# Attention products of two pairs of heads issued together at every second pair

## The diff under test

On TensorE, `attend` ran once at each pair, for the pair before. Now it runs at odd pairs only, for the two pairs before (at pair 1 for pair 0 alone), between the next scores and the turning; the last one stays behind the loop. VectorE divides at the same places, two pairs in a row, and at odd pairs it inverts the sums after these divisions instead of first. No instruction is added or taken away, and buffers and waits stay as they are.

```diff
                 for i in range(pairs):
                     if i + 1 < pairs:
                         scores(i + 1)
-                    if i > 0:
-                        attend(i - 1)
+                    if i % 2 == 1:
+                        for j in range(max(i - 2, 0), i):
+                            attend(j)
                     turn_probs(i)
                     h = half_after(l, i)
...
                 for i in range(pairs):
-                    invert_sums(i)
+                    if i % 2 == 0:
+                        invert_sums(i)
                     if i + 1 < pairs:
                         row_max(i + 1)
...
-                    if i >= 1:
-                        divide(i - 1)
+                    if i % 2 == 1:
+                        for j in range(max(i - 2, 0), i):
+                            divide(j)
+                        invert_sums(i)
                     copy_probs(i)
```

## What the kernel has to compute

```python
def _gqa(q, k, v):
    s = jnp.einsum('bqgrd,bkgd->bgrqk', q, k).astype(F32)
    pr = jax.nn.softmax(s, axis=-1).astype(v.dtype)
    return jnp.einsum('bgrqk,bkgd->bqgrd', pr, v)
...
    o = lax.map(lambda qb: _gqa(qb, k_all, v_all), q_blocks)        # latent tokens: 512 keys
...
    oc = _gqa(qc.reshape(bc, lc, ATTN_KV_HEADS, ATTN_Q_PER_KV, ATTN_HEAD_DIM), kc, vc)   # context: 256 keys
```

## The kernel as it stood

| quantity | value |
|---|---|
| median of 3 runs | 1210.33 us (1209.53 to 1211.54) |
| profiled execution | 1211.26 us, span 1209.2 us |
| TensorE busy | 1175.9 us (97%) |
| VectorE busy | 826.8 us (68%) |
| ScalarE busy | 527.9 us (44%) |
| GpSimd busy | 16.3 us (1%) |
| 305 to 372 us (attention of layer 0): TensorE busy | 63.64 of 67.00 us |
| 955 to 990 us (attention of layer 1): TensorE busy | 34.36 of 35.00 us |
| granted TensorE clock in both stretches | 1.00 |

### Its profile

How to read it: one execution, slowest core, us unless ns; L and a number is a source line. 1 busy time by engine, 2 the same in 40 slices (tenths; PEclk the granted TensorE clock), 3 DMA queues, 4 the chain that set the end, 5 groups by cost and what they waited for, 6 DMA issues and landing times. The chain is left out here.

```text
span 1209.2 us, 16485 instructions
## 1 busy us (share of the span) xinstructions
PE 1175.9 (97%) x6628; PEld 952.8 (79%) x6628; DVE 826.8 (68%) x1297; ACT 527.9 (44%) x911; POOL 16.3 (1%) x35
## 2 busy tenths in 40 slices
PE   6999999999999999999999999999989999999998
PEld 4768777787667778888887778779888788889887
DVE  5746467869766838777656666575699876776674
ACT  4534544642544532231122323264785555443454
POOL 0000000000100000000000000000000010000000
PEclk9999999999999999999999999999999999999999
DMA  9843244421012255565565454323434224655653
GB/s 337 271 136 128 89 138 132 147 70 53 18 36 70 70 173 168 184 206 191 174 220 186 163 180 160 112 71 94 136 105 123 71 71 139 191 183 184 191 175 123
DMA packets 132419, 171.35 MB, mean 142 GB/s; under 512 B 9300, under 2 KB 112374, under 8 KB 132344
## 3 DMA queue, kind: packets, MB, share of 16 engines
q1 hardware_dynamic: 131860, 170.12, 43.9%
q10 hardware_dynamic: 484, 0.18, 0.1%
HBM read 169.24 MB, written 1.05 MB: 141 GB/s over the span
## 5 line engine op out<-in xcount | busy, mean ns | idle before, releaser
L1861 DVE TENSOR_TENSOR w_lo<-w_raw,w_hi 128x1024 fp32r<-128x1024 f32 (+2 forms) x220 | 264.2, 1206 | 148.6 <-ACT w_hi L1480 146.5
L1480 ACT ACTIVATE w_hi<-w_raw 128x1024 fp32r<-128x1024 f32 (+2 forms) x220 | 228.5, 1042 | 292.5 <-DMA w_raw<-in_w_gu_dram 140.6
L736 PE MATMUL ps<-h_hi,w_hi 128*128 128x512 f32 (+1 forms) x576 | 218.4, 379 | 1.5 <-ACT gate L1788 0.8
L738 PE MATMUL ps<-h_hi,w_lo 128*128 128x512 f32 (+1 forms) x576 | 212.7, 369 | 0.0
L737 PE MATMUL ps<-h_lo,w_hi 128*128 128x512 f32 (+1 forms) x576 | 212.4, 369 | 0.0
L736 PE MATMUL ps<-f_hi,w_hi 128*128 128x512 f32 (+1 forms) x472 | 167.7, 355 | 2.1 <-DVE xT L2290 1.6
L738 PE MATMUL ps<-f_hi,w_lo 128*128 128x512 f32 (+1 forms) x472 | 162.5, 344 | 0.0
L736 PEld LDWEIGHTS ps<-h_hi,w_hi 128*128 128x128 f32 x576 | 108.5, 188 | 28.3 <-issue 9.6
L738 PEld LDWEIGHTS ps<-h_hi,w_lo 128*128 128x128 f32 x576 | 108.4, 188 | 18.8
L737 PEld LDWEIGHTS ps<-h_lo,w_hi 128*128 128x128 f32 x576 | 108.6, 189 | 17.4
L747 PE MATMUL ps<-h_hi,w_hi 128*128 128x512 f32 x320 | 113.3, 399 | 0.6 <-DVE w_lo L1861 0.6
(11 more groups left out here) (346 smaller groups left out, 1871.6 us busy)
## 6 DMA issues: line engine op xcount, KB each, us to landing
w_raw<-in_w_gu_dram SPq DMA_DIRECT2D x88, 512.0 KB, 3.6
w_raw<-in_w_in_dram SPq DMA_DIRECT2D x60, 512.0 KB, 3.7
w_raw<-in_w_down_dram SPq DMA_DIRECT2D x32, 512.0 KB, 3.5
m_even<-in_w_mod_dram SPq DMA_DIRECT2D x14, 1024.0 KB, 5.8
m_odd<-in_w_mod_dram SPq DMA_DIRECT2D x14, 1024.0 KB, 5.8
m_raw<-in_w_mod_dram SPq DMA_DIRECT2D x24, 512.0 KB, 5.5
m_first<-in_w_mod_dram SPq DMA_DIRECT2D x16, 512.0 KB, 10.4
w_raw<-in_w_out_dram SPq DMA_DIRECT2D x16, 512.0 KB, 3.4
```

The source lines that it names most:

```text
L736: mm(o, w_hi[:, i % RING, w], hi[:, 0:n], start=first and k == 0, stop=False)
L738: last = mm(o, w_lo[:, i % RING, w], hi[:, 0:n], start=False, stop=final and k == nk - 1)
L1480: A(w_hi[:, i % RING, w], w_raw[:, i % RING, w], ACT.Copy).then_inc(w_hi_done, 1)
L1861: TT(w_lo[:, i % RING, w], w_raw[:, i % RING, w], w_hi[:, i % RING, w].bitcast(F32), ALU.subtract).then_inc(w_lo_done, 1)
```

## On the chip

New time over old: 1.0049, so close to no change.

The changed kernel takes 1217.15 us (median of 6 runs, 1216.30 to 1218.71), the kernel before, run beside it, 1211.21 us: 5.9 us slower, a ratio of 1.0049 with a 95% interval of 1.0039 to 1.0060. The profiled execution has a span of 1216.3 us; the granted TensorE clock is again 1.00 in both attention stretches.

The account below looks back on a forecast made before the run. TensorE, busy 97% of the span, was taken as the bound, with the softmax loop of 3.46 us just beneath in attention. The terms' sum of 5.4 us, less 0.4, gave 1215.3 us, range 1212.4 to 1217.6.

Parts of the forecast that it names:

- two pairs at 1.2 us each: Layer 0, pairs 4 and 6: TensorE sits idle for the products taken out, a loss of 1.2 us each.
- pair 8 at 1.05: Layer 0, pair 8: its moved products are still of 512 keys, an estimated loss of about 1.05 us.
- pair 10 at 0.8: Layer 0, pair 10 with 256 keys: a loss of about 0.8 us, as products and broadcast take 0.76.
- the first pairs at 0.3: Layer 0, pair 2: an estimated loss of about 0.3 us, since its successor waits for the Hyena features anyway.
- layer 1 at 1.2: Layer 1: only pair 2 lacks a half projection, so a loss of 1.2 us there.
- the last pairs: The last four pairs: a gain of about 0.3 us, as moved products fill waits for copies.
- slack: 0.4 us taken off the sum, for slack that the weight feed gives back later.
- VectorE's order: Divisions on VectorE: their order matters little, as both end while TensorE turns the probabilities; no size given.
- The way to the other side: Second head's scores need half the time, the loop shrinks, products fill copy waits: about 1208.5 us; chance of faster 0.09.

## Afterwards

### Why the prediction came true, and where a step of it missed

**The main cause.** Scores of the next pair go into the one pair of PSUM banks that the softmax of this pair must leave first. From the end of one scores to the end of the next this loop takes 3.45 us for 512 keys: 2.35 us to the end of the second head's softmax, 1.10 us for the scores behind it. In the kernel before, scores, products (1.19 us) and turning filled 3.46 us of TensorE at a pair without a half projection, so products cost almost nothing there. The change moves them to the next pair, where a half projection already fills more than the loop. The empty pair (no products, no half projection) is not shorter (3.45 us), the next one is 1.28 us longer. Pairs 4 to 11 of layer 0 lose 1.28 + 1.23 + 1.15 + 0.84 = 4.5 us in this way. The runs show it from both sides: with four double products (two sets in a row) at pairs whose empty neighbour has a half projection the kernel took 1210.80 us, ratio 0.9997 (0.9986 to 1.0008) to the kernel before; with the same four one pair earlier, where the neighbour has none, 1214.70 us, ratio 1.0036 (1.0023 to 1.0050). And with the change left as it is but layer 0's half projections moved into the empty pairs it took 1213.91 us, layer 0's stage was back at 61.17 us, and of the two attention stages only layer 1's was still longer, by 1.41 us.

**The sum.** It was forecast at 5.4 us (its terms make 5.45) less 0.4, so 1215.3 us in a range of 1212.4 to 1217.6. This stood on 1210.33 us for the kernel before: 5.0 us more were forecast and 5.9 measured (1217.15 against 1211.21), inside the range and above the likeliest case. In the two traces the attention stages grow by 6.35 us. Term by term: two pairs at 1.2 us each were 1.28 and 1.23; pair 8 at 1.05 was 1.15; pair 10 at 0.8 was 0.84; the first pairs at 0.3 were 0.19; layer 1 at 1.2 was 1.39.

**What was left out.** Most terms came out larger, by 0.03 to 0.19 us. Part of this is that two sets of products in a row cost a little by themselves, which the forecast put at nothing. The second set of products starts 0.26 us after the turning of the sums starts; the turning of probabilities, in the same place, starts 0.17 us after it (330.18 to 330.44 and 331.46 to 331.63). That is 0.09 us per double. Layer 1 shows such a cost where no scores wait: its pairs 4 to 7 all have a half projection, and still the double sets at pairs 5 and 7 add 0.15 us each (from the scores of pair 5 to those of pair 7 9.43 us, before 9.28; from there to the last turning of the sums 9.40, before 9.25). The other 1.09 us of layer 1's 1.39 lie ahead of them, where the one pair that the change emptied stands. The Trainium skill, TensorEngine Tiling, section Key Properties, says that a change of the tiling mode drains the engine. Here the turning uses the array at 128 by 128 and the products at 128 by 64, and the trace agrees with a small cost in that place, though no run here took the change of mode away by itself.

**The step that missed: the last pairs.** Pairs 12 to 15 of layer 0 were forecast to gain 0.3 us, since moved products would fill waits for copied probabilities; they lost 0.27. TensorE of the changed kernel (scores of pair 14, products of pair 14, products of pair 15):

```profile
363.69 1.15 PE L1218 MATMUL ps<-qkT 64*128 64x256 f32 x4 [0.59 <-ACT prob L1673]
...
369.56 0.66 PE L1252 MATMUL ps<-probT,v_nat 128*64 128x128 f32 x8 [0.52 <-ACT probT L1682]
...
371.67 0.66 PE L1252 MATMUL ps<-probT,v_nat 128*64 128x128 f32 x8 [0.76 <-DVE probT L2349]
```

Most of the loss, 0.23 us, is the main cause once more, which the forecast did not count here: no half projection follows pair 12 either. Its loop stays as long as before (2.33 us from the end of pair 13's scores to the end of pair 14's, before 2.34), with 0.59 us of waiting, and pair 13, which takes both sets of products, grows from 2.53 to 2.76 us. Behind the scores of pair 15 nothing was gained: 4.73 us to the last turning of the sums, before 4.69. The products of pair 13 did move in front of a wait for copies, but the waits stayed: 0.52 and 0.76 us, before 0.70 and 0.70. ScalarE of the changed kernel shows why for the first one:

```profile
368.99 0.20 ACT L1673 ACTIVATION_READ_ACCUMULATOR prob<-ps,sm 128x1 f32 x1
369.08 0.38 ACT L1682 ACTIVATE probT<-ps 128x256 f32<-128x256 f32 x1
```

The copy of pair 14's turned probabilities stands on ScalarE behind the softmax of pair 15, which ends at 369.19; the products of pair 14 start at 369.56. The copy ends 1.93 us after the scores of pair 15 (369.46 after 367.53), before 1.92 (363.74 after 361.82). Products put into this wait on TensorE cannot make it end sooner.

**The other step that missed: slack.** 0.4 us were taken off for time that the weight feed would give back; no row of the trace stood behind this term. Between the two attention stages TensorE took 589.62 us before and 589.68 after, and behind the second 222.1 and 222.0; nothing came back. This miss and the one at the last pairs both made the forecast too low, so none of them cancelled another.

**What held without change.** VectorE's order was said to matter little: with its part of the change alone the kernel took 1211.67 us, ratio 1.0000 (0.9991 to 1.0010). The way to the other side was that scores of the second head alone would take half the time; they do not. Where TensorE starts the scores when the first head's softmax is done, they take 1.72 us to the next instruction instead of 1.06, and end 1.10 us after the second softmax.

**How the profile tells it.** The kernel before shows no wait of TensorE at pairs 4 to 11, which reads as if TensorE alone set the time. Only the comparison of two distances shows the loop: TensorE's own work from scores to scores (about 3.2 us, an estimate from rows: scores 1.06, products 1.19, turning 0.97) and the distance that the trace has (3.46). The Trainium skill, Perfetto Trace Analysis, section Identifying Performance Opportunities, says that the same gap repeating on an engine that should be saturated can mean too little PSUM or SBUF for the next tile. The trace of the changed kernel agrees in form: 0.6 us before the scores four times, where the scores wait for the softmax to leave their banks. A second pair of banks for the scores was not tried.

A limit remains: a kernel with the double products at all even pairs took 1218.29 us, against an expectation of 1211. From pair 4 to pair 12 it was level with the kernel before (32.63 and 32.66 us), but it opened other gaps, of 1.64 and 1.69 us among the first pairs and 1.27 us near the end, and behind the last two of these the granted TensorE clock was 0.50 for 3 us each; the first of these two stretches made the first half projection 1.6 us longer (4.54 us, before 2.95). So part of its loss is the clock and not the loop. The explanation covers the middle of the stage by run and trace; for the ends it is read from traces only.

### What to carry to other kernels

Before work is moved out of a stretch, compare the stretch's length with the latency loop that runs through it: if the two are equal, the moved work was free where it stood and costs its full time where it goes. Work may be collected where the place that it leaves holds something else of the same length, as the half projection here. A move that is free in the middle of a loop must be checked at its first and last rounds separately.

### What the runs showed of the hardware that was not expected

The scores of two heads (64 rows of the array each) take 1.06 us to the next instruction's start when both may start together, and 1.72 us when the first starts at its own softmax and the second must wait; counted from the second softmax they took 1.10 us. With 256 keys it was 0.68 us from the second softmax (356.22 to 356.90), and 0.63 when both may start together. A head that started early thus gained nothing in these rows.

The granted TensorE clock fell to 0.50 within the attention stage in one kernel only, soon after waits of 1.69 and 1.27 us. A wait of 1.64 us in the same kernel was followed by 1.00 (313 to 318 us), and so was one of 1.20 us in the kernel with the half projections moved. What decides between them is not shown.
